# Inverses of the gated delta rule in another issue order, and turned keys copied by ScalarE in the gated recurrence

### What is the reference?

```python
def gla_chunk_scan(q, k, v, log_f, s0):          # the gated recurrence
    def step(state, inp):
        qc, kc, vc, fc = inp
        cum = jnp.cumsum(fc, axis=2)
        diff = cum[:, :, :, None, :] - cum[:, :, None, :, :]
        decay = jnp.where(incl, jnp.exp(jnp.where(incl, diff, 0.0)), 0.0)
        attn = jnp.einsum('bhtd,bhsd,bhtsd->bhts', qc, kc, decay)
        o = jnp.einsum('bhtd,bhde->bhte', qc * jnp.exp(cum), state) + jnp.einsum('bhts,bhse->bhte', attn, vc)
        ...

def gated_delta_chunk_scan(q, k, v, beta, log_a, s0):   # the gated delta rule
    ...
    kk = jnp.einsum('bhntd,bhnsd->bhnts', kn, kn).astype(jnp.float32)
    a_mat = jnp.where(strict, bn[..., :, None] * kk * decay, 0.0) + jnp.eye(DN_CHUNK, dtype=jnp.float32)
    rhs = jnp.concatenate([kn.astype(jnp.float32) * (bn * jnp.exp(cum))[..., None],
                           vn.astype(jnp.float32) * bn[..., None]], axis=-1)
    sol = lax.linalg.triangular_solve(a_mat, rhs, left_side=True, lower=True, unit_diagonal=True)
    ...
```

### What was edited?

In `recurrence`, ScalarE copies the turned keys (VectorE did), the sum of the keys of both directions is gone, and the diagonal comes from two products that accumulate in PSUM. In `prepare`, the masking of each chain stands right behind its gram on VectorE, then come `ident - transposed Z` of all four chains, then `ident - Z` of all four, and only then the maskings of the first doubling level. `product(out, pairs)` is a chain of matmuls that accumulate into `out`.

```diff
 def act_keys(unit):
     if unit >= 2:
         act.wait_ge(o_out, unit - 1)
+    act.wait_ge(k_turned, unit + 1)
+    act.copy(kTs[u].rearrange("p d t -> p (d t)"), b[0][:, 0:256]).then_inc(k_copied, 1)
     for d in range(2):
...
-def dve_keys(unit):
-    n, h, u, cols, b = place(unit)
-    dve.wait_ge(k_turned, unit + 1)
-    if unit >= 2:
-        dve.wait_ge(o_out, unit - 1)
-    dve.tensor_copy(kTs[u].rearrange("p d t -> p (d t)"), b[0][:, 0:256]).then_inc(k_copied, 1)
-    dve.wait_ge(k_copied, unit + 1)
-    dve.tensor_tensor(ksums[u], kTs[u][:, 0, :], kTs[u][:, 1, :], ADD).then_inc(k_summed, 1)
-
 def pe_diagonal(unit):
     n, h, u, cols, b = place(unit)
-    pe.wait_ge(k_summed, unit + 1)
-    mm(b[3][:, 0:P], ksums[u], qh[:, h, cols]).then_inc(diag_out, 1)
+    pe.wait_ge(k_copied, unit + 1)
+    product(b[3][:, 0:P], [(kTs[u][:, d, :], qh[:, h, cols]) for d in range(2)]).then_inc(diag_out, 1)
...
 # prepare, on_pe
             for u, step, d in chains:
-                pe.wait_ge(by_dve[u], v0 + 5)
+                pe.wait_ge(by_dve[u], v0 + 4)
                 for h in range(HH):
                     ins = pe.transpose(b1[:, h * P:(h + 1) * P], h4(Z)[:, h, :], ident)
...
-                    pe.wait_ge(by_dve[u], v0 + 6 + 3 * (li - 1))
+                    pe.wait_ge(by_dve[u], v0 + 6 + 3 * (li - 1) if li > 1 else v0 + 5)
                     heads_mm(b0, lambda h: (h4(NT_)[:, h, :], h4(Tm)[:, h, :])).then_inc(by_pe[u], 1)
...
 # prepare, on_dve
                 dve.wait_ge(decay_done, 4 * turn + u + 1)
                 dve.tensor_tensor(NT_, b0, Dm, MUL).then_inc(by_dve[u], 1)
+                dve.wait_ge(by_dve[u], v0 + 3)
+                dve.tensor_tensor(h4(Z), h4(NT_), rep(mask[d][:, 0:P], HH), MUL).then_inc(by_dve[u], 1)
             for u, step, d in chains:
-                dve.wait_ge(by_dve[u], v0 + 3)
-                dve.tensor_tensor(h4(Z), h4(NT_), rep(mask[d][:, 0:P], HH), MUL).then_inc(by_dve[u], 1)
-                dve.wait_ge(by_dve[u], v0 + 4)
+                dve.wait_ge(by_pe[u], p0 + 4)
+                dve.tensor_tensor(h4(Tm), rep(ident, HH), h4(b1), SUB).then_inc(by_dve[u], 1)
+            for u, step, d in chains:
                 dve.tensor_tensor(h4(TTm), rep(ident, HH), h4(Z), SUB).then_inc(by_dve[u], 1)
             for li in range(1, LAST + 1):
                 for u, step, d in chains:
                     if li == 1:
-                        dve.wait_ge(by_pe[u], pt)
-                        dve.tensor_tensor(h4(Tm), rep(ident, HH), h4(b1), SUB).then_inc(by_dve[u], 1)
+                        dve.wait_ge(by_dve[u], v0 + 6)
                     dve.wait_ge(by_pe[u], pt + 1)
                     dve.tensor_tensor(h4(Z), h4(b0), rep(mask[1 - d][:, li * P:(li + 1) * P], HH), MUL).then_inc(by_dve[u], 1)
```

More of the change, by code:

```diff
@@ L1582, in build @@
     kT2 = take(2 * P).rearrange("p (d t) -> p d t", d=2)
-    ksum = take(P)
     att = take(P)
@@ L1848, in build @@
     kTs = [kT2, take(2 * P).rearrange("p (d t) -> p d t", d=2)]
-    ksums, atts = [ksum, take(P)], [att, take(P)]
+    atts = [att, take(P)]
     HG_UNITS = 2 * HH
-    k_turned, k_copied, k_summed, span_out, span_exp = (signal("k_turned"), signal("k_copied"), signal("k_summed"),
-                                                        signal("span_products"), signal("span_exp"))
+    k_turned, k_copied, span_out, span_exp = (signal("k_turned"), signal("k_copied"), signal("span_products"),
+                                              signal("span_exp"))
     diag_out, diag_done, q_scaled, k_scaled = signal("diagonals"), signal("diagonals_masked"), signal("levels_q"), signal("levels_k")
@@ L2021, in on_dve @@
                 for stage, unit in step:
-                    if stage == 0:
-                        dve_keys(unit)
-                    elif stage == 1:
+                    if stage == 1:
                         dve_diagonal(unit)
@@ L2444, in on_dve @@
                 dve.tensor_tensor(NT_, b0, Dm, MUL).then_inc(by_dve[u], 1)
+                dve.wait_ge(by_dve[u], v0 + 3)
+                dve.tensor_tensor(h4(Z), h4(NT_), rep(mask[d][:, 0:P], HH), MUL).then_inc(by_dve[u], 1)
             for u, step, d in chains:
                 (NT_, Tm, TTm, Z, Dm), cols, n, b0, b1 = of(u, step, d)
-                dve.wait_ge(by_dve[u], v0 + 3)
-                dve.tensor_tensor(h4(Z), h4(NT_), rep(mask[d][:, 0:P], HH), MUL).then_inc(by_dve[u], 1)
-                dve.wait_ge(by_dve[u], v0 + 4)
+                dve.wait_ge(by_pe[u], p0 + 4)
+                dve.tensor_tensor(h4(Tm), rep(ident, HH), h4(b1), SUB).then_inc(by_dve[u], 1)
+            for u, step, d in chains:
+                (NT_, Tm, TTm, Z, Dm), cols, n, b0, b1 = of(u, step, d)
                 dve.tensor_tensor(h4(TTm), rep(ident, HH), h4(Z), SUB).then_inc(by_dve[u], 1)
```

### Where does the old version spend its time?

The page is one execution under the profiler, slowest core; times in us unless marked ns, Lnnn a source line. Parts: engine busy times, 40 slices in busy tenths (PEclk is TensorE's granted clock), DMA queues, the critical chain, the costliest instruction groups (busy, mean ns, idle before and its releaser), DMA issues. The chain is left out here.

```text
span 1930.3 us, 23895 instructions
## 1 busy us (share of the span) xinstructions
PE 1785.6 (93%) x9782; PEld 1499.7 (78%) x9782; DVE 1209.9 (63%) x1872; ACT 592.6 (31%) x724; POOL 108.1 (6%) x252
## 2 busy tenths in 40 slices
PE   7899998999999999999998789797989899999996
PEld 2667577999888799988987564697888788778885
DVE  1465855999746399883124777667573453498884
ACT  1121223333200233334253222200001443467672
POOL 0210000111010000000001410000000000000000
PEclk9886999999899899999799989899899799999998
DMA  9762005888655557760033001000000453498981
GB/s 395 256 264 109 1 1 196 299 316 318 243 207 229 196 219 290 275 241 1 1 131 131 1 1 66 1 1 1 1 1 1 176 217 131 160 371 325 345 340 50
DMA packets 39553, 313.90 MB, mean 163 GB/s; under 512 B 4384, under 2 KB 4384, under 8 KB 20896
## 3 DMA queue, kind: packets, MB, share of 16 engines
q1 hardware_dynamic: 20736, 243.35, 32.4%
q0 software_dynamic: 18720, 69.21, 9.9%
HBM read 311.50 MB, written 1.05 MB: 162 GB/s over the span
## 5 line engine op out<-in xcount | busy, mean ns | idle before, releaser
L151 PE MATMUL bank<-arena,ring 128*128 128x256 f32 (+2 forms) x1520 | 384.5, 415 | 14.0 <-PEq L224 4.8
L151 PEld LDWEIGHTS bank<-arena,ring 128*128 128x128 f32 x1520 | 288.8, 196 | 97.8 <-issue 51.0
L151 PE MATMUL bank<-arena 128*128 128x128 f32 (+5 forms) x2132 | 298.4, 304 | 44.7 <-DVE arena L1954 12.2
L151 PEld LDWEIGHTS bank<-arena 128*128 128x128 f32 (+3 forms) x2132 | 261.6, 198 | 67.0 <-DVE arena L1921 14.7
L151 PE MATMUL bank<-ffn_in_parts,gate_up_high 128*128 128x512 f32 x704 | 248.2, 395 | 0.0
L2824 DVE TENSOR_TENSOR expert_low<-ring,expert_high 128x2048 fp32r<-128x2048 f32 x96 | 215.4, 2286 | 45.9 <-ACT expert_high L2820 45.9
L151 PE MATMUL bank<-ffn_in_parts,ring_low 128*128 128x256 f32 x704 | 197.8, 281 | 0.0
L2820 ACT CAST expert_high<-ring 128x2048 fp32r<-128x2048 f32 x96 | 178.4, 1911 | 61.6 <-PE bank L151 57.6
L452 DVE SCALAR_TENSOR_TENSOR arena<-arena,silu_c 128x1024 f32<-128x1024 f32 x126 | 156.0, 1279 | 7.3 <-DMA arena<-back 7.3
L151 PEld LDWEIGHTS bank<-ffn_in_parts,gate_up_high 128*128 128x128 f32 x704 | 132.2, 188 | 27.8 <-issue 0.5
L151 PE MATMUL bank<-expert_high,slot_tokens_high 128*128 128x512 f32 x320 | 129.7, 405 | 9.0 <-DVE x L2992 6.0
(11 more groups left out here) (313 smaller groups left out, 2376.7 us busy)
## 6 DMA issues: line engine op xcount, KB each, us to landing
ring<-stream SPq DMA_DIRECT2D x43, 3072.0 KB, 10.9
ring<-moe SPq DMA_DIRECT2D x96, 1024.0 KB, 4.9
arena<-back POOLq DMA_DIRECT2D x128, 512.0 KB, 5.1
par<-params SPq DMA_DIRECT2D x1, 2818.0 KB, 17.4
ring<-stream SPq DMA_DIRECT2D x1, 2048.0 KB, 25.7
x<-xin SPq DMA_DIRECT2D x1, 1024.0 KB, 5.7
arena<-ctx SPq DMA_DIRECT2D x1, 1024.0 KB, 7.7
arena<-ctx POOLq DMA_DIRECT2D x1, 1024.0 KB, 5.4
```

The source lines that it names most:

```text
L151: return pe.matmul(out_, lhsT, rhs, start=start, stop=stop, **kw)
```

### What were the times without the change?

| what | before |
|---|---|
| median of 3 runs | 1926.25 us |
| profiled execution, its own time | 1932.27 us |
| its span | 1930.3 us |
| TensorE matmuls busy | 1785.6 us, 93% of the span |
| VectorE busy | 1209.9 us, 63% |
| ScalarE busy | 592.6 us, 31% |
| mean granted TensorE clock | 0.94 of full speed |
| gated recurrence | about 1038 to 1130 us of the span |
| inverses, first turn | about 1226 to 1318 us |
| inverses, second turn | about 1333 to 1424 us |

### What was predicted before the run?

The prediction took the first inverse level as bound by chains going one at a time, with neither engine full, and later levels by TensorE. Two turns at 8 to 11 us, recurrence 0: 1926 less about 19, 1907 us, range 1900 to 1914.

### Faster or slower?

Faster: a run takes 0.95% less time than it did.

| | before | after |
|---|---|---|
| median | 1926.29 us (4 runs, 1924.27 to 1928.91) | 1908.35 us (4 runs, 1906.42 to 1908.93) |
| ratio | | 0.9905, interval 0.9891 to 0.9919 |
| profiled execution, its span | 1932.27 us, 1930.3 us | 1906.42 us, 1904.4 us |
| TensorE matmuls busy | 1785.6 us | 1768.5 us |
| VectorE busy | 1209.9 us | 1207.0 us |

The kernel is 17.9 us faster. In a second comparison the kernel after took 1907.38 us against 1930.55 us, a ratio of 0.988 (0.9856 to 0.9903).

What follows compares the result with a forecast made beforehand.

Steps and rivals of the forecast that it cites:

- the levels behind would only shift: Inverses, levels after the first: bound by dense TensorE work, they would start earlier with no gain of their own.
- the order as its one mechanism: First level of the inverses: four products follow one another instead of one chain at a time, 8 to 11 us a turn.
- the clock as a side condition: First level's products: second products begin near 1246 at full TensorE clock, 1249 at half, against 1256.9 before.
- its two cases: First level of the inverses, TensorE at half or full clock: 8 or 11 us gained in each of two turns.
- a shorter row of operations: First level on VectorE: eight gram and masking operations end near 1240.4, four Tm near 1243; TensorE can begin near 1241.
- GpSimd's new overlap: Gated recurrence: GpSimd starts scaling earlier, beside another part of VectorE's scaling; counted within 0, 1 us either way.
- The forecast of slower: Inverses: TensorE at half clock through two more levels a turn, 11 us each, 44 against 19, 1951 us; chance 0.02.

### Why was the prediction right?

**The cause.** The kernel is faster because the first doubling level of the inverses no longer takes its four chains one at a time. Before, VectorE wrote a chain's Tm only after it had masked the product of the chain ahead, so TensorE and VectorE took turns: in turn one 3.45 us a chain, the fourth masking 10.36 us behind the first. After, all four Tm are written first and TensorE's four products take 3.84 us as one group. The opening of each turn, from the first gram product on VectorE to the level's first subtraction, fell from 24.56 and 24.23 us to 12.94 us. With this part of the change alone the kernel took 1905.8 us beside 1907.38 us for the whole change and 1930.55 us for the kernel before. With only the loop that writes Tm moved, 1912.6 us beside 1928.45.

**The size, and the clock in it.** The prediction measured each turn up to the level's second products. It gave 8 us a turn if TensorE stayed at half clock in the first products and 11 if it ran at full clock, and summed to about 19 us, 1907 us; 1908.35 us was measured. By that measure the turns fell from 21.9 and 20.8 us to 10.9 us each: 21.0 us, near the upper end of its 16 to 22, because the clock held: granted 1.00 after, 0.50 in the same work before. Up to the first subtraction it is 22.9 us, since the second products too began at half clock before. The prediction also said that the levels behind would only shift, and they did: 55.4 us in turn one of both kernels.

The part of the clock was tried by itself. In the old order, with products nobody reads put into TensorE's waits, the granted clock stayed at 1.00, the stretch was 19.9 us in both turns, and the kernel took 1919.86 us, 8.6 us less than the 1928.45 us beside it. So about 9 us are the clock and about 14 us the order. The prediction had the order as its one mechanism and the clock as a side condition, worth 3 us a turn; it is worth some 4.5, two fifths of the stretch's gain.

That 1907 us lies 1.4 us from the measured time is partly luck. The 19 us are the middle between its two cases, while one of them, the full clock, is what happened. A dip of the clock between the turns then took 1.5 us back (32 products of TensorE in 5.68 us instead of 4.17), so that the traces give 21.7 us from the first gram product of turn one to the last subtraction of turn two, and two comparisons of whole kernels gave 17.9 and 23.2 us.

**What the maskings behind the grams do.** The prediction counted them as a shorter row of operations ahead of TensorE's first product, which it put near 6 us behind the first gram product. That is the larger part of it. With only Tm moved, the first product began 9.65 us behind the first gram product in both turns, and the stretch was 16.9 and 15.7 us; with the maskings behind the grams and `ident - Z` behind Tm as well, the product began after 6.05 us and the stretch was 12.94 us. The smaller part is the clock. With only Tm moved, the transpositions still came 2.11 us behind the grams, the clock fell there (0.66 us for the first transposition, 1.11 us for the last in turn one), and from the start of the first product to the fourth masking it took 5.5 us in turn one and 4.3 us in turn two, where the four products of the whole change took 3.84 us. That feeding TensorE sooner keeps the clock up fits the granted clock of 1.00 in both turns of all three traces with the whole reordering; it was not tried apart from the shorter row.

**Products at half clock between waits.** In turn one of the kernel before, three of the four products took 2.08 us each with 1.38 us of idle before them, at a granted clock of 0.50:

```profile
1247.94 2.08 PE L151 MATMUL bank<-arena 128*128 128x128 f32 x8 [1.38 <-DVE arena L2457]
```

The same products took 1.16 us where the waits were filled.

The Trainium skill, "TensorE: Matmul & The Clock Gate", section "HAM oscillation — how this bites in real kernels", describes a kernel whose bursts of matmuls are shorter than the DMA waits between them, so that the engine drops to half rate and each next burst starts slow. The trace agrees with the half rate, but not with that proportion: here the waits were shorter than the products.

**The gated recurrence.** The prediction said that VectorE's copy and sum lay inside a wait and that removing them brings 0, with 1 us either way. The runs agree, though they cannot resolve 1 us: this part alone gave a ratio of 1.0004 (0.9992 to 1.0016). But the 0 is a sum of more than the prediction counted. The wait behind the removed operations grew from 0.59 to 1.25 us, as it said. It also named GpSimd's new overlap, and put it at nothing; that overlap costs time. GpSimd starts its scaling earlier and beside VectorE's scaling of the second direction, which went from 1.03 to 1.82 us for seven operations, while that of the first direction, which GpSimd had overlapped before, went from 1.45 to 1.03. Where the clock is full, the step from unit to unit grew from 10.16 to 10.65 us, which would be 3.4 us over seven steps. The stage as a whole does not show that cleanly, because TensorE's clock dips in it, in different units from one trace to the next: the mean granted clock was 0.88 to 0.92 in four traces with the old recurrence and 0.90 to 0.96 in three with the new one, and the stage took 90.6 to 92.7 us and 91.9 to 93.6 us. So that the part came out at 0 is in part luck. With GpSimd held until VectorE is through, the step was 9.97 us, the stage 87.2 us and the kernel 1899.91 us beside 1928.45 us for the kernel before. Against the old 10.16 us that is 0.2 us a unit for the freed VectorE time once the overlap is gone; the rest of the stage's gain over the kernel before stands beside a granted clock of 0.98 instead of 0.88, and what raised the clock there was not tried.

**The forecast of slower** asked for two more levels of each turn at half clock in the kernel after. The granted clock behind the opening was 1.00 there in both turns, so its condition did not arise.

**What stays open.** The gain was 17.9 us in one comparison and 23.2 us in another; the kernel before varied from 1924 to 1934 us over all of them, the kernel after from 1906 to 1910. Whether the clock dips of other stages make up that spread was not tried.

### What carries over to other kernels?

When several independent chains pass between two engines, look at the order within each engine's loop: one operation of chain n+1 that stands behind a wait of chain n makes all chains serial, and the profile shows it as two engines that wait for each other in turn, chain after chain. Such a stretch costs more where TensorE's clock falls in it (here 3.45 us a chain instead of 2.54), so read the granted clock of the stretch itself. And before moving an operation to an idle engine, see whose start it released: the engine it lets go earlier may run beside something it did not run beside before.

### What did the runs show of the hardware that was not expected?

- The clock fell without a long pause. In turn one of the kernel before, TensorE was idle for 2.11 us behind the grams and 0.67 us between the first two transpositions (0.66 and 0.82 us long); from the third one on the granted clock was 0.50, and it stayed there through idle times of 1.38 us with products of 2.08 us between them. In turn two it came back to 1.00 for one product of 1.16 us and fell again behind it.
- The same pause did not always do the same. Behind the last level of turn one TensorE was idle for 1.70 us in both kernels; the 32 products behind it took 4.17 us at a granted clock of 1.00 before, and 5.68 us at 0.70 after.
- Filling the waits with products that nothing reads paid: more TensorE work, 1919.86 us instead of 1928.45.
- GpSimd beside VectorE hurt one side only. Seven 128x64 operations of VectorE took 1.82 us instead of 1.03, while GpSimd's fourteen took 4.09 us before, 4.10 after and 4.06 where GpSimd was held back. Seven predicated copies, which read the new data from PSUM, took 2.38 us beside GpSimd and 2.38 without it. The Trainium skill, "SBUF — State Buffer", section "Who interferes with whom", has a VectorE instruction with two SBUF inputs contend with a GpSimd instruction that reads SBUF; the stretched operations here are of that kind, and the trace agrees.
